# A decoder trunk on eight cores: the second half's input is loaded in small pieces during the first up projection

### What does this kernel compute?

```python
def trunk_layer(h, p_i, st_a, st_p, st_c, pos0, ...):
    z = rms_norm(h, g_mix) @ w_in
    a_v, a_g, u_b, c_b, c_c, c_x = jnp.split(z, ...)
    ge = jnp.concatenate([st_a, a_v * jax.nn.sigmoid(a_g)], axis=1)
    out_a = jax.nn.silu(layer_norm(causal_depthwise_conv(ge, conv_a_w) + conv_a_b, ln_a_g, ln_a_b))
    out_b = multiscale_pool(concat([st_p, u_b]), pos0) @ pool_w * pool_scale
    ve = jnp.concatenate([st_c, c_c * c_x], axis=1)
    out_c = c_b * causal_depthwise_conv(ve, conv_c_w)      # width 3
    h = h + jnp.concatenate([out_a, out_b, out_c], axis=-1) @ w_out
    h = h + jnp.square(jax.nn.relu(rms_norm(h, g_mlp) @ w_up)) @ w_down      # 1024 -> 4096 -> 1024
    h = h + jax.nn.sigmoid(rms_norm(h, g_ple) @ w_ple_gate) * (p_i @ w_ple_proj)
    return h, new_a, new_p, new_c
```

### Which lines change?

The 24 loads of x of the second half (3 tiles x 8 chunks) no longer stand in one burst behind the mixer of the first pass. They are issued behind the state loads, and each waits for an up chunk of the first pass: three loads for each of up chunks 0 to 7. The consumers wait on the same semaphores. Apart from that, the samples' convolution sums get three rows of scratch, one for each chunk j, where one row served all three.

```diff
@@ alloc
+        self.SMX = [small[:, at:at + 16] for at in (96, 112, 176)]
@@ tap_phases, older_tap, gated_c (VectorE)
-                nc.vector.tensor_scalar(self.SMT[:, 1, :], self.STV[:, j, 2:18], w2, None, op0=ALU.mult)
+                nc.vector.tensor_scalar(self.SMX[j], self.STV[:, j, 2:18], w2, None, op0=ALU.mult)
...
-                s = self.SMT[:, 1, :]
+                s = self.SMX[j]
...
-                nc.vector.tensor_tensor(self.MIX[:, 5 + j, 1024:1040], cb[:, t.wp:t.w], self.SMT[:, 1, :], op=ALU.mult)
+                nc.vector.tensor_tensor(self.MIX[:, 5 + j, 1024:1040], cb[:, t.wp:t.w], self.SMX[j], op=ALU.mult)
@@ sp_program
                 sp.wait_ge("mm", "cb", 0, 2, SEG_TILES[0][-1].idx)
                 sp.wait_ge("pld", 0, 0)
                 sp.wait_ge("mix_c", 0, 1, SEG_TILES[0][-1].idx)
-                for t in SEG_TILES[1]:
-                    load_x(t)
...
                 nc.sync.dma_start(out=self.ncs[l], in_=self.scc[l][:, 1:2, :]).then_inc(*M.dma("shift_out"))
+            for k, (t, c) in enumerate([(t, c) for t in SEG_TILES[1] for c in range(8)] if n == 0 else []):
+                sp.wait_ge("mm", "up", 0, k // 3, SEG_TILES[0][-1].idx)
+                load_x(t, [c])
```

### What did one profiled run look like?

One profiled execution on the slowest core, in us unless ns is written; L12 is line 12 of the kernel. 1 busy time (PEld: TensorE's weight loads), 2 busy tenths in 40 slices (PEclk: granted clock), 3 DMA queues, 4 the chain that ended last, 5 costly groups with the idle time before them and its releaser, 6 DMA issues.

```text
span 1557.2 us, 25635 instructions; the slowest of 8 cores (1541.4 to 1557.2 us)
## 1 busy us (share of the span) xinstructions
PE 1477.2 (95%) x8597; PEld 832.0 (53%) x8668; DVE 778.9 (50%) x1342; ACT 587.2 (38%) x1134; POOL 538.2 (35%) x719
## 2 busy tenths in 40 slices
PE   4879999999998999999999899999999799999996
PEld 1534444445465666666464344444556466666654
DVE  5883533424756456522486353341285644433276
ACT  4255543002256654211336544400223575431135
POOL 1625341325222444133431524123442063412415
PEclk9989999999998999999999999999999999999998
DMA  8469554454835545354664655444583545645823
GB/s 185 80 123 209 84 79 61 76 82 71 140 54 95 86 70 81 55 82 81 96 107 73 133 75 75 75 69 69 86 125 61 90 63 83 85 81 109 150 57 111
DMA packets 115710, 142.76 MB, mean 92 GB/s; under 512 B 50592, under 2 KB 57792, under 8 KB 115520
## 3 DMA queue, kind: packets, MB, share of 16 engines
q0 software_dynamic: 58256, 106.08, 45.7%
q1 hardware_dynamic: 57328, 35.04, 8.3%
HBM read 232.13 MB, written 16.95 MB: 160 GB/s over the span
## 4 chain that ended last, share of the span: by engine, by line
PE 84%; DVE 6%; issue 3%; DMA 3%; ACT 2%; SPq 0%; POOL 0%; DVEq 0%; ACTq 0%; POOLq 0%
PE pb L646 49%; PE pb L820 28%; PE pb L659 3%; PE pb L725 2%; DMA yd<-R 1%; DMA H<-xt 1%; DMA WS<-w_up 1%; DVE N L1053 1%; DVE RS L1264 1%; DVE H L1053 1%; PE pb L738 0%; DVE R L1053 0%; DVE R L1274 0%; DMA R<-yd 0%; DVE pb L1388 0%
## 5 line engine op out<-in xcount | busy, mean ns | idle before, releaser
L646 PE MATMUL pb<-N,WS 128*128 128x384 bf16 (+2 forms) x3556 | 633.6, 340 | 11.0 <-ACT R L997 4.0
L646 PEld LDWEIGHTS pb<-N,WS 128*128 128x128 bf16 x3584 | 353.9, 99 | 284.8 <-issue 32.5
L820 PE MATMUL pb<-R,WS 128*128 128x512 bf16 (+2 forms) x2444 | 432.7, 339 | 1.1
L820 PEld LDWEIGHTS pb<-R,WS 128*128 128x128 bf16 x2464 | 240.9, 98 | 191.9 <-issue 1.0
L1372 DVE TENSOR_SCALAR pb<-pb 128x512 f32<-128x512 f32 (+2 forms) x320 | 187.7, 595 | 241.9 <-PE pb L646 217.9
L913 ACT ACTIVATE SQ<-H 128x512 bf16<-128x512 f32 (+2 forms) x250 | 134.7, 540 | 356.1 <-DVE H L1382 327.4
L1029 ACT ACTIVATE R<-pb 128x512 bf16<-128x512 f32 (+2 forms) x320 | 162.8, 514 | 243.0 <-DVE pb L1372 242.4
L1381 DVE TENSOR_TENSOR pb<-pb,RS 128x512 f32<-128x512 f32 (+2 forms) x80 | 47.7, 596 | 288.1 <-PE pb L820 282.7
L1487 POOL TENSOR_TENSOR R<-R,SQ 128x384 f32<-128x384 f32 (+4 forms) x130 | 131.5, 1018 | 173.8 <-ACT SQ L913 167.4
L646 PE MATMUL pb<-R,WS 128*128 128x512 bf16 (+2 forms) x885 | 176.4, 354 | 1.6 <-DVE R L1053 0.9
L646 PEld LDWEIGHTS pb<-R,WS 128*128 128x128 bf16 x896 | 90.3, 101 | 79.5 <-issue 19.9
(11 more groups left out here) (179 smaller groups left out, 1234.6 us busy)
## 6 DMA issues: line engine op xcount, KB each, us to landing
WS<-w_up POOLq DMA_DIRECT2D x128, 256.0 KB, 3.8
WS<-w_down POOLq DMA_DIRECT2D x124, 256.0 KB, 4.7
WS<-w_in POOLq DMA_DIRECT2D x59, 256.0 KB, 4.9
WS<-w_out POOLq DMA_DIRECT2D x32, 256.0 KB, 4.9
WS<-w_pg POOLq DMA_DIRECT2D x24, 256.0 KB, 9.7
H<-xt SPq DMA_DIRECT2D x16, 256.0 KB, 13.7
yt<-H SPq DMA_DIRECT2D x16, 256.0 KB, 4.7
gd<-R SPq DMA_DIRECT2D x12, 256.0 KB, 9.9
```

What stands on the lines that cost most here:

```text
L646: ins = nc.tensor.matmul(pb[:, 0:cols], self.WS[self.wslot[i]][:, k0 + k, :], rhs(k), start=(at == 0), stop=(at == len(order) - 1))
L820: ins = nc.tensor.matmul(pb[:, 0:t.w], self.WS[self.wslot[i]][:, k, :], self.HID[:, kq * 8 + k, t.lo:t.lo + t.w], start=(kq == 0 and k == ...
```

### How long did it take before?

| | before |
|---|---|
| time, median of 3 runs | 1550.92 us (1548.87 to 1552.1) |
| the profiled execution: its time | 1558.29 us |
| its span on the slowest core (core 6) | 1557.2 us |
| spans of cores 0 to 3 | 1543.7, 1545.8, 1545.7, 1541.4 us |
| spans of cores 4 to 7 | 1556.8, 1551.2, 1557.2, 1551.2 us |
| mean granted TensorE clock, cores 0 to 3 / 4 to 7 | 0.983 / 0.975 |
| TensorE matmul busy | 1477.2 us (95% of the span) |
| VectorE, ScalarE, GpSimd busy | 50%, 38%, 35% |
| moved by DMA | 142.76 MB, 92 GB/s |

### What was expected?

TensorE, busy 95% of the span, was taken as the bound, through its waits and clock. 1550.9 less 3.2 (2.5 us wait, 0.7 us clock) gave 1547.7 us, with 8 in 10 between 1543.0 and 1552.0 us.

### What happened to the run time?

The kernel needs nearly the same time, 0.37% less.

| | before | after |
|---|---|---|
| time, median of the undisturbed runs | 1550.4 us | 1545.2 us |
| ratio, 95% interval | | 0.9963 (0.9948 to 0.9978) |
| span on the slowest core of the profiled execution | 1557.2 us (core 6) | 1543.7 us (core 1) |
| spans of cores 0 to 3 | 1541.4 to 1545.8 us | 1538.7 to 1543.7 us |
| spans of cores 4 to 7 | 1551.2 to 1557.2 us | 1533.3 to 1536.4 us |

The change makes the kernel 0.37% faster, 5.7 us by the ratio (1550.4 x 0.0037); the two medians lie 5.2 us apart.

A forecast was written before the change was run, and what follows sets the result against it.

The forecast's parts named there:

- the weights land in a few microseconds: Start of first `up`: state loads done before up weights are issued; last weight's 12.67 us landing shrinks, TensorE's wait vanishes.
- 2.5 us from the slowest core: Start of first `up`: core 6, the slowest, loses its whole wait for up weights, 2.5 us.
- 0.7 us for the clock: Clock dips there: a microsecond or two if busy transfers had part in them; 0.7 us entered as a guess.
- core 0's wait of 7.6 us: Start of first `up`: core 0 waited 7.6 us for the weights but had 13.5 us to spare.
- the slowest core gains least from the wait: Whole kernel: therefore the time sits near the 0.2% border (3.1 us); faster 0.46, within 0.2% 0.42, slower 0.12.
- The loads of x in `up`: In `up`, about 160 to 178 us: DMA near full again, but landings stay hidden and x arrives before its squares are due.
- the ring of eight: Weight buffers in `up`: eight blocks, each lasting TensorE some 3.5 us, so a landing of ten microseconds stays hidden.
- The rows of scratch: Rows for the samples' taps: no operation and no wait on one in-order engine changes; gain nothing.
- The feared end at 1555 us: Refills in `up` land late, TensorE waits some 7 us and its clock falls: about 1555 us; slower had 0.12.
- The four buffers: End of the heads of `up`, 160 us: first four buffers freed together just when twelve loads of x become due.

The follow-up runs named there:

- the second measurement: The whole change unaltered, measured again beside the kernel before in a second session: 1537.82 us, ratio 0.9947 (0.9920 to 0.9975).

### Why was the prediction right in direction and too small in size?

**Main cause.** The kernel became 5.7 us faster because TensorE no longer waits for the first weights of the first up projection, and its clock no longer falls behind that wait. With the loads of x put behind the up chunks and nothing else changed, the kernel took 1540.0 us against 1549.0 us with only the scratch rows changed. In the latter TensorE waited 6.0 us for these weights, as the mean of the cores, and the stage from the first matmul of `out` to the first of `down` in the first pass was 8.5 us longer.

**What stood ahead of the weights.** The prediction said that with the burst of x gone the weights land in a few microseconds. That holds: on core 0 they took 3.8 to 6.6 us after the change. But it puts down to the burst of x what x and the state transfers did together. GpSimd issues the four up weights that are needed first at 127 to 136 us, and TensorE, at full clock, is due for them at 140 to 144 us. Four orders were measured; the ratio is that to the kernel before:

| ahead of or beside the first up weights | wait, mean of cores | stage | ratio |
|---|---|---|---|
| x, then states (as before, with the new rows) | 6.0 us | 149.4 us | 1.0007 |
| states, then x | 3.25 us | 145.9 us | 0.9983 |
| x alone (states at 152 us) | 0 | 141.0 us | 0.9949 |
| states alone (x at 152 us) | 0 | 141.0 us | 0.9951 |

With the states alone ahead, they are nearly through when the weights are issued: the DMA share falls to 0.60 or less at 122 to 128 us, and to 0.01 or less on three cores. With x alone ahead, the share is still 1.0 when the first weights are issued, but what is left of x drains in time. With both it stays near 1.0 up to 146 us or later. SyncE issues x and the states and GpSimd the weights, and yet they delay each other: on core 0 before, the up weights issued at 129 to 137 us took 9.8 to 15.4 us to land, and with the state transfers put off to 152 us 4.8 to 6.7 us. The Trainium skill (DMA: Bandwidth & Descriptors, "Issuing engines are not separate DMA queues") says that transfers issued from SyncE, ScalarE and GpSimd interleave on the same 16 DMA engines. The traces agree: transfers of SyncE delay those of GpSimd, by the landings just given.

**The size.** The prediction took 2.5 us from the slowest core and 0.7 us for the clock as a guess, 3.2 in all; 5.7 us were measured at first, and 8.2 us later on by the ratio (0.9947 of 1547.9 us), 10.1 us by the medians (1547.9 less 1537.8). The term that was mis-sized is what the wait costs. The landing of the weights sets when `up` begins, so a core that comes to it slowly waits little. Core 6, the slowest in the profile before, had run most of `out` at a clock of 0.81 to 0.90, which had already eaten a part of what it would have waited: there the wait was 2.5 us, yet the stage got 5.0 us shorter once clock and wait were both gone. Where the clock was full ahead of the wait, the wait was 4.7 to 7.8 us, and the clock was 0.50 to 0.58 in the 6 us window in which `up` began; with it the stage was some 2.5 us longer still. The traces of cores 0 to 3 before showed much the same (waits of 5.8 to 7.6 us, then a clock of 0.53 to 0.62). The prediction named core 0's wait of 7.6 us, but read it only as that of a core with 13.5 us to spare, and put no wait beyond 2.5 us and no clock lost behind it into its sum.

**The step that failed.** The prediction held that the slowest core gains least from the wait, and that the time therefore sits near 0.2%. It took that core from one profiled execution, of 1558.3 us, which was longer than each of the timed ones it was to stand for (1548.9 to 1552.1 us). Which core is slowest changes from one execution to the next: in 14 executions of the kernel before, in a later session (1546.2 to 1550.9 us), it was seven different ones. In the profiles the lower clock was on cores 4 to 7 before and on cores 0 to 3 after. In the five executions of the changed kernel that the first measurement rests on (1544.4 to 1546.4 us) the slowest core was always one of 0 to 3. In the profiled one these took 144.4 us for the stage, and in the second measurement cores 0 and 1, at a clock of 1.00, took 140.8 us, so some 3.6 us of the gain were hidden by it. So the measured 1545.2 us lies inside the predicted 1543.0 to 1552.0 us partly by luck: two errors went opposite ways, a wait priced too low and a clock that was down on one die after the change as well. At the later ratio of 0.9947 the same 1550.4 us would have become 1542.2 us, outside the range. The Trainium skill (TensorE: Matmul & The Clock Gate, Part 1) tells of a peak-current limit that takes a whole die to 13/16 of the clock. The 0.81 on cores 4 to 7 at 128 to 134 us, with 1.00 on cores 0 to 3, agrees with that in level and in taking one die. Other rows do not agree: the Trainium skill has the limit come once three cores of a die run dense matmuls and hold while the load lasts, but here all four cores of a die did so, and with x behind the up chunks and nothing else changed all eight stood at 1.00 from 116 to 190 us. In the second measurement of the whole change cores 2 and 3 stood at 0.81 from 128 to 190 us, and cores 0 and 1 of the same die at 1.00. The measurement decides: dense matmuls on a die are not enough for the limit in this kernel, and what brought the 0.81 on is not shown by any run here.

**What held.** The loads of x in `up` made no new wait. They came at 150 to 154 us and not at 160, since up chunk 0 ends before the second tile's part of chunks 1 to 3; the up weights then took up to 13.3 us to land (core 6), and the ring of eight hid it. The rows of scratch gave nothing (1.0007). The feared end at 1555 us, with a wait at the refill of the first four buffers, did not come: no core shows any wait for weights in `up`. Its premise did not hold either. The four buffers were not freed together: on core 0 GpSimd issued their refills at 152.3, 154.1, 155.8 and 157.5 us, one for each chunk that ended.

**What stays open.** Why the clock was down on one die in the first measurement and seldom in the later ones, with the same transfers. With x spread over fourteen up chunks it was 1.00 on all cores, but so it was with x over eight, beside it on the same chip, and DMA was full in both. How the first 5.7 us divide between the wait and the clock of a die is open too, since the profiles before and after differ in both. And no run tells whether the states count by bytes or by packets.

### What carries over to other kernels?

When an engine waits for a load, count all that is in flight when the load is issued, whoever issued it, and see how long it takes to drain. Two sets that are each harmless may add up, and then moving the smaller one is enough: here putting off 2.0 MB of state loads and copies, not needed that early, was worth as much as putting off 4.3 MB of x (0.9949 and 0.9951). Price a wait for a landing from the cores that arrive at full clock, since a slow one hides a part of it; and add what the clock loses behind it. Don't take the core that sets the time from one profiled execution, if its time lies outside those that it is to explain.

### What did the runs show of the hardware that was not expected?

- With only the scratch rows changed, waits of 4.7 to 7.8 us at the border of `out` and `up` went with a granted clock of 0.50 to 0.58 in the 6 us window in which `up` began, and 0.67 to 1.00 in the next. Waits of 2.3 to 4.5 us, in the kernel with the states ahead of one burst of x, went with 0.72 to 0.83 in the lowest window. But on cores 4, 6 and 7 before, which ran a part of `out` at 0.81 and then waited 2.3 to 3.3 us, it was 1.00 in the windows behind the wait, and `up` took the 111.6 us that it takes without one. Without the wait the stage ran at 1.00 on all cores in three kernels (only the loads of x moved, x spread over fourteen up chunks, the states put off), and on four and on six of the eight cores in the two measurements of the whole change.
- The same 24 loads of x took SyncE 14.1 us (core 0) and 14.4 us (core 6) to issue right behind the mixer's last transfer, and 22.7 and 26.6 us right behind the seven state transfers. What holds SyncE there was not tested.
